# A hybrid decoder layer on 8 cores: w_in kept by blocks, w_up staged from the seventh slot on and cast on GpSimd alone, the last slot reordered

### What is the reference?

```python
def _layer(x, c, C0, n0, m0, buf, pos0, ...):
    sh1, sc1, ga1, sh2, sc2, ga2 = split(silu(c) @ w_ada + b_ada, 6)
    hn = rmsnorm(x, g_pre1) * (1 + sc1) + sh1
    z = hn @ w_in                       # q, k, v, o (512 each), 8 gates, u (512)
    C1, n1, m1, h = mlstm(q, k, v, logsigmoid(fg), ig, C0, n0, m0)   # 4 heads x 128, recurrent
    h = rmsnorm(h, g_head) * sigmoid(o)
    p_out, buf1 = pool_mixer(u, buf, pos0, w_pool, pool_scale)       # windows 2, 4, 8, 16
    x = x + ga1 * rmsnorm(concat(h, p_out) @ w_out, g_post1)
    hn2 = rmsnorm(x, g_pre2) * (1 + sc2) + sh2
    f = square(relu(hn2 @ w_up)) @ w_down       # 1024 -> 4096 -> 1024
    x = x + ga2 * rmsnorm(f, g_post2)
    return x, C1, n1, m1, buf1
```

### What was edited?

w_in is kept as five blocks of 512 columns, each contiguous in SBUF, so that a block of w_up (the same size) fits over one of them and needs only that block's last product in slot 6. Blocks 0 to 4 of w_up go over v, o, q, k, u in this order. Blocks 0 and 1 are loaded and cast in slot 6; the last piece of w_ada is loaded one slot earlier. All casts of w_up and w_down are on GpSimd. Slot 7's order on TensorE, ScalarE and VectorE is written anew, with eight `up` groups of tile 0 in it, whose relu goes through a buffer of its own (`rlE`). The state n is turned on TensorE before it is stored.

```diff
-WIN = (("u", 2056, 2048), ("v", 1024, 1024), ("o", 1536, 1536), ("q", 0, 0), ("k", 512, 512))
+WIN = (("u", 2056, 4), ("v", 1024, 2), ("o", 1536, 3), ("q", 0, 0), ("k", 512, 1))
+UPHOME = (2, 3, 0, 1, 4)
+UPFREE = (("v", 7, 1), ("o", 7, 1), ("qk", 7, 1), ("qk", 7, 3), ("u", 7, 1))
-UP7 = 12
+UP7 = 16
-    w_in_t = sb("w_in_t", [128, 8, 2560], BF16)
+    w_in_t = sb("w_in_t", [128, 5, 8, 512], BF16)
-    wup = [sb(f"wup{b}", [128, 8, 512], BF16, over=base + b * 8192) for b in range(5)]
+    wup = [sb(f"wup{b}", [128, 8, 512], BF16, over=base + UPHOME[b] * 8192) for b in range(5)]
+    rlE = sb("rlE", [128, 2, 512], over=offs["Cb0"]); pto = sb("pto", [16, 512], over=offs["kT"])
-    stage_of.update({n: (x + 2) % 3 for x, n in enumerate(last)})
+    stage_of.update({n: (x + 2) % 3 if x >= 6 else x % 2 for x, n in enumerate(last)})
     def up_free(e, blk):
         if blk < 5:
-            e.wait_ge(*at("full", "u", 7, 1))
+            e.wait_ge(*at("full", *UPFREE[blk]))
...
 # TensorE, slot i of 0 to 6
                 ada(*late[2 * i - 2][1:])
+                if i == 6: ada(*late[11][1:])
...
-            if i:
+            if 1 <= i < 6:
                 ada(*late[2 * i - 1][1:])
...
 # TensorE, slot 7
-        readout(7, 0)
-        wo(6, 0)
-        hT_T(9)
-        readout(7, 1)
-        s_mix()
...
-        up(0, 0, T); up(0, 2, T)
+        up(0, 0, T)
+        wo(6, 0)
+        readout(7, 0)
+        up(0, 2, T)
+        e.wait_ge(*at("upc", 1, 0)); e.wait_ge(*at("upc", 1, 1))
+        up(0, 4, T)
+        readout(7, 1)
         wo(6, 1)
+        hT_T(9)
         hh(7, 0)
-        up(0, 4, T); up(0, 6, T)
+        up(0, 6, T)
         hh(7, 1)
-        s_wo()
+        last_n()
         up(0, 8, T)
+        up(0, 10, T)
+        s_mix()
         wo(7, 0)
+        s_wo()
+        e.wait_ge(*at("upc", 3, 0)); e.wait_ge(*at("upc", 3, 1))
+        up(0, 12, T)
         s_sum(1)
-        up(0, 10, T)
         wo(7, 1)
+        up(0, 14, T)
...
 # ScalarE, slot 7 and the two first MLP tiles: relu and sums in the same new order, and
-        cast_up(3, 1)
-        cast_up(4, 1)
-            if blk < 3:
-                cast_up(5 + blk, 1)
-            else:
-                cast_down((blk - 3) // 2, 1 + 2 * ((blk - 3) % 2))
-        cast_down(2, 3); cast_down(3, 1); cast_down(3, 3)
...
 # GpSimd
+            if i == 6:
+                cast_up(0, 0); cast_up(0, 1)
+            if i:
                 residual("wo", i - 1, 0)
             history(i)
+            if i == 6:
+                cast_up(1, 0); cast_up(1, 1)
             scaled_q(i + 1, 0); scaled_q(i + 1, 1)
             mask(i + 1, 0); mask(i + 1, 1)
         window_sums(7)
+        cast_up(2, 0); cast_up(2, 1)
         residual("wo", 5, 1)
-        cast_up(0, 0); cast_up(0, 1)
+        cast_up(3, 0)
         residual("wo", 6, 0)
-        for blk in range(1, 3):
+        cast_up(3, 1)
+        cast_up(4, 0)
+        residual("wo", 6, 1)
+        cast_up(4, 1)
+        cast_up(5, 0)
+        residual("wo", 7, 0)
+        cast_up(5, 1)
+        residual("wo", 7, 1)
+        for blk in range(6, 8):
             cast_up(blk, 0); cast_up(blk, 1)
...
         for cb in range(4):
-            cast_down(cb, 0); cast_down(cb, 2)
+            for q in range(4):
+                cast_down(cb, q)
...
 # DMA queue: in slot 6 and 7
+            if i == 6:
+                up_piece(0, 0); up_piece(0, 1)
...
+            if i == 6:
+                up_piece(1, 0); up_piece(1, 1)
...
-        up_piece(0, 0); up_piece(0, 1); up_piece(1, 0)
+        up_piece(2, 0); up_piece(2, 1)
         load_xq(6, 0); load_xq(6, 1)
+        up_piece(3, 0)
+        up_piece(3, 1)
...
-        for blk in range(5, 8):
-            up_piece(blk, 0); up_piece(blk, 1)
+        up_piece(7, 0); up_piece(7, 1)
         for cb in range(4):
             for q in range(4):
                 down_piece(cb, q)
```

More of the change, by code:

```diff
@@ L132, in program @@
     base = place["at"]
-    w_in_t = sb("w_in_t", [128, 8, 2560], BF16); w_out_t = sb("w_out_t", [128, 8, D], BF16)
+    w_in_t = sb("w_in_t", [128, 5, 8, 512], BF16); w_out_t = sb("w_out_t", [128, 8, D], BF16)
     early = place["at"]
@@ L262, in down_free @@
     def down_free(e):
-        for ev in (("o_n",), ("o_C",), ("o_pool",), ("o_ps1", 3), ("s_x1",), ("full", "hT", 9, 1), ("st_x1", 7, 0), ("st_x1", 7, 1)):
+        for ev in (("o_n",), ("o_C",), ("o_pool",), ("o_ps1", 3), ("s_x1",), ("full", "hT", 9, 1), ("st_x1", 7, 0), ("st_x1", 7, 1), ("f", 0, UP7 - 2)):
             e.wait_ge(*at(*ev))
@@ L293, in gates, with fm2, tm @@
             ins.then_inc(*sig("pe", "full", "g", i))
-        def fm2(name, i, p, c0):
+        def fm2(name, i, p, blk):
             bk = take(e, name, i, p)
             for h in range(2):
-                c = c0 + (2 * p + h) * 128
+                c = (2 * (p % 2) + h) * 128
                 for k in range(8):
-                    ins = e.matmul(bk[:, h * T:(h + 1) * T], lhsT=w_in_t[:, k, c:c + 128], rhs=hT[:, k, 0:T], start=(k == 0), stop=(k == 7))
+                    ins = e.matmul(bk[:, h * T:(h + 1) * T], lhsT=w_in_t[:, blk, k, c:c + 128], rhs=hT[:, k, 0:T], start=(k == 0), stop=(k == 7))
             ins.then_inc(*sig("pe", "full", name, i, p))
-        def tm(name, i, j, c0):
+        def tm(name, i, j, blk):
             bk = take(e, name, i, j)
             for k in range(8):
-                ins = e.matmul(bk, lhsT=hT[:, k, j * 128:(j + 1) * 128], rhs=w_in_t[:, k, c0:c0 + 512], start=(k == 0), stop=(k == 7))
+                ins = e.matmul(bk, lhsT=hT[:, k, j * 128:(j + 1) * 128], rhs=w_in_t[:, blk, k, :], start=(k == 0), stop=(k == 7))
             ins.then_inc(*sig("pe", "full", name, i, j))
@@ L431, in s_proj @@
                 for h in range(4):
-                    rhs = w_in_t[:, k, 0:2048].rearrange("p (a c) -> p a c", a=4)[:, :, h * 128:(h + 1) * 128]
+                    rhs = w_in_t[:, 0:4, k, h * 128:(h + 1) * 128]
                     ins = e.matmul(bk[32 * h:32 * h + 32, :].rearrange("p (a c) -> p a c", a=4), lhsT=hTs[:, k, :], rhs=rhs,
@@ L438, in s_proj @@
                 for g in range(4):
-                    e.matmul(bk[32 * g:32 * g + 32, 0:128], lhsT=hTs[:, k, :], rhs=w_in_t[:, k, 2048 + g * 128:2048 + (g + 1) * 128],
+                    e.matmul(bk[32 * g:32 * g + 32, 0:128], lhsT=hTs[:, k, :], rhs=w_in_t[:, 4, k, g * 128:(g + 1) * 128],
                              start=(k == 0), stop=(k == 7))
@@ L519, in tensor_program @@
         win_cast(e, "u")
-        fm2("u", 0, 0, 2048); fm2("u", 0, 1, 2048)
+        fm2("u", 0, 0, 4); fm2("u", 0, 1, 4)
         win_cast(e, "v")
-        tm("v", 0, 0, 1024); tm("v", 0, 1, 1024)
+        tm("v", 0, 0, 2); tm("v", 0, 1, 2)
         gt(0)
         win_cast(e, "o")
-        tm("o", 0, 0, 1536); tm("o", 0, 1, 1536)
+        tm("o", 0, 0, 3); tm("o", 0, 1, 3)
         win_cast(e, "q")
@@ L529, in tensor_program @@
         win_cast(e, "k")
-        fm2("qk", 0, 2, 0); fm2("qk", 0, 3, 0)
+        fm2("qk", 0, 2, 1); fm2("qk", 0, 3, 1)
         s_proj()
@@ L540, in tensor_program @@
                 ada(*late[2 * i - 2][1:])
-            tm("v", i + 1, 0, 1024); tm("v", i + 1, 1, 1024)
+                if i == 6: ada(*late[11][1:])
+            tm("v", i + 1, 0, 2); tm("v", i + 1, 1, 2)
             if i == 1:
@@ L550, in tensor_program @@
             if i >= 3: s_qC(4 * i - 11)
-            tm("o", i + 1, 0, 1536); tm("o", i + 1, 1, 1536)
+            tm("o", i + 1, 0, 3); tm("o", i + 1, 1, 3)
             readout(i, 1)
-            if i:
+            if 1 <= i < 6:
                 ada(*late[2 * i - 1][1:])
@@ L557, in tensor_program @@
             if i >= 3: s_qC(4 * i - 10)
-            fm2("qk", i + 1, 2, 0); fm2("qk", i + 1, 3, 0)
+            fm2("qk", i + 1, 2, 1); fm2("qk", i + 1, 3, 1)
             if i == 1: s_hist()
@@ L563, in tensor_program @@
             hh(i, 0)
-            fm2("u", i + 1, 0, 2048); fm2("u", i + 1, 1, 2048)
+            fm2("u", i + 1, 0, 4); fm2("u", i + 1, 1, 4)
             if i >= 3: s_qC(4 * i - 9)
@@ L579, in up, with last_n @@
             ins.then_inc(*sig("pe", "full", "up", t, m))
+        def last_n():
+            bk = take(e, "nT")
+            e.wait_ge(*at("Cst", 7, 1))
+            e.matmul(bk[0:4, 0:128], lhsT=Cst[:, :, 128], rhs=ident[:, :], start=True, stop=True).then_inc(*sig("pe", "full", "nT"))
         front(7)
@@ L623, in tensor_program @@
             if blk == 2:
+                s_hT(1)
+            if blk == 4:
                 spread(5)
-            if blk == 3:
-                s_hT(1)
         for t in range(2):
@@ L686, in cast_win @@
             e.wait_ge(*at("piece", "win", blk, half))
-            c = next(w[2] for w in WIN if w[0] == blk)
+            b = next(w[2] for w in WIN if w[0] == blk)
             src = staged(("win", blk, half), 4)
-            e.activation(out=w_in_t[:, 4 * half:4 * half + 2, c:c + 512], in_=src[:, 0:2, :], func=AF.Copy).then_inc(*sig("act", "win", blk, half, "act"))
```

(121 more changed lines are left out.)

2 lines of the change are left out of this document (removed).

### Where does the old version spend its time?

One profiled execution on the slowest core, in us unless ns is written; L12 is line 12 of the kernel. 1 busy time (PEld: TensorE's weight loads), 2 busy tenths in 40 slices (PEclk: granted clock), 3 DMA queues, 4 the chain that ended last, 5 costly groups with the idle time before them and its releaser, 6 DMA issues.

```text
span 950.3 us, 17797 instructions; the slowest of 8 cores (929.3 to 950.3 us)
## 1 busy us (share of the span) xinstructions
PE 790.7 (83%) x6210; PEld 538.7 (57%) x6210; DVE 383.9 (40%) x720; ACT 382.5 (40%) x785; POOL 213.6 (22%) x193
## 2 busy tenths in 40 slices
PE   0565778988999997838499989999899998998995
PEld 0333454645646755526387877567476583674852
DVE  0141653574465476722341025233343363442511
ACT  2154554756576676422553134234123232141311
POOL 3101280424245244623222030020000000000001
PEclk9877997999999999878699999999999999999998
DMA  8988946759567576677999333001022040120201
GB/s 211 294 257 229 305 137 213 246 98 167 204 211 250 174 235 236 211 141 232 307 290 293 119 109 115 1 25 69 22 78 78 23 136 21 56 79 22 68 1 45
DMA packets 83854, 142.80 MB, mean 150 GB/s; under 512 B 7510, under 2 KB 51222, under 8 KB 82726
## 3 DMA queue, kind: packets, MB, share of 16 engines
q1 hardware_dynamic: 83766, 141.65, 48.9%
HBM read 120.17 MB, written 21.92 MB: 150 GB/s over the span
## 4 chain that ended last, share of the span: by engine, by line
PE 64%; DMA 12%; DVE 6%; issue 5%; ACT 5%; SPq 4%; POOL 2%; another core or an unknown queue 0%; POOLq 0%; DVEq 0%; ACTq 0%
PE ps L577 20%; PE ps L663 18%; PE ps L300 7%; PE ps L637 6%; DMA stg<-w_up 5%; PE ps L306 4%; DMA stg<-w_ada 3%; PE ps L363 3%; DMA stg<-w_out 1%; PE ps L375 1%; ACT junk L682 1%; DVE ftmp L1097 1%; DVE fT L1319 1%; SPq L1667 1%; SPq L1582 1%
## 5 line engine op out<-in xcount | busy, mean ns | idle before, releaser
L663 PE MATMUL ps<-wdn,fT 128*128 128x512 bf16 x768 | 170.9, 384 | 16.4 <-DVE fT L1319 9.3
L663 PEld LDWEIGHTS ps<-wdn,fT 128*128 128x128 bf16 x768 | 75.3, 99 | 110.1 <-issue 23.7
L577 PE MATMUL ps<-hT,wup 128*128 128x256 bf16 (+1 forms) x1024 | 123.5, 284 | 16.8 <-ACT GA L839 8.7
L679 ACT ACTIVATE rl<-ps 128x512 f32<-128x512 f32 (+1 forms) x144 | 79.4, 555 | 125.6 <-PE ps L577 94.4
L1097 DVE SCALAR_TENSOR_TENSOR ftmp<-ps,stat,GA 128x1024 f32<-128x1024 f32 x32 | 41.0, 1282 | 217.3 <-ACT stat L726 217.2
L1440 POOL TENSOR_TENSOR stg<-stg,ftmp 128x1024 f32<-128x1024 f32 x16 | 37.9, 2368 | 388.0 <-DVE ftmp L1097 388.0
L1319 DVE TENSOR_TENSOR fT<-rl 128x512 bf16<-128x512 f32 x112 | 86.3, 786 | 95.6 <-ACT rl L679 95.6
L577 PEld LDWEIGHTS ps<-hT,wup 128*128 128x128 bf16 x1024 | 102.4, 101 | 36.2 <-issue 17.8
L577 PE MATMUL ps<-hTb,wup 128*128 128x256 bf16 x1024 | 116.6, 277 | 0.0
L577 PEld LDWEIGHTS ps<-hTb,wup 128*128 128x128 bf16 x1024 | 101.8, 99 | 14.2
L682 ACT ACTIVATE junk<-ps 128x1024 bf16<-128x1024 f32 x32 | 32.7, 1021 | 186.6 <-PE ps L663 143.2
(11 more groups left out here) (240 smaller groups left out, 906.3 us busy)
## 6 DMA issues: line engine op xcount, KB each, us to landing
stg<-w_ada SPq DMA_DIRECT2D x24, 1024.0 KB, 10.3
stg<-w_up SPq DMA_DIRECT2D x16, 1024.0 KB, 8.8
stg<-w_down SPq DMA_DIRECT2D x16, 1024.0 KB, 7.7
stg<-w_in SPq DMA_DIRECT2D x10, 1024.0 KB, 13.9
xn<-x_p SPq DMA_DIRECT2D x16, 512.0 KB, 7.5
mub<-muscr SPq DMA_DIRECT2D x16, 512.0 KB, 5.7
xq<-x_p SPq DMA_DIRECT2D x16, 512.0 KB, 7.9
x1scr<-xq SPq DMA_DIRECT2D x16, 512.0 KB, 4.7
```

Source lines behind the costliest of these rows:

```text
L577: ins = e.matmul(bk[:, h * T:h * T + n], lhsT=wup[(m + h) // 4][:, k, (m + h) % 4 * 128:((m + h) % 4 + 1) * 128], rhs=hTm(t)[:, k, 0:n], s ...
L663: ins = e.matmul(pv[:, half * 512:(half + 1) * 512], lhsT=fT[0][:, k, j * 128:(j + 1) * 128], rhs=wdn[:, k, half * 512:(half + 1) * 512], ...
L679: e.activation(out=out, in_=src, func=func, **kws_).then_inc(*sig("act", "read", *group))
```

### What were the times without the change?

| | |
|---|---|
| median of the runs | 952.66 us |
| the profiled execution: its own time, span | 951.83 us, 950.3 us |
| TensorE busy | 790.7 us (83%) |
| VectorE, ScalarE, GpSimd busy | 383.9, 382.5, 213.6 us |
| chain that ended last | PE 64%, DMA 12%, of it `stg<-w_up` 5% |
| spans of the 8 cores | 929.3 to 950.3 us |
| granted clock of the 8 cores, mean | 0.94 to 0.95 |
| first and last issue of a w_up piece | 367.6 and 457.7 us |
| first and last issue of a w_down piece | 460.0 and 514.0 us |
| one cast of a piece, GpSimd and ScalarE | 1.89 and 1.91 us |
| casts of w_up: GpSimd, ScalarE | 11, 5 |

### What was expected?

TensorE, with most work but not kept fed from 380 to 504 us, allowed at most 49 us; 23.7 of gaps, about 5 of smaller ones and half of 12 from clock made 34 us: 918 us, 8 in 10 between 902 and 942.

### Faster or slower?

The edit saved 3.0% of the run time.

The changed kernel took 926.86 us (median), the kernel before 956.13 us beside it; their ratio is 0.9703, 95% interval 0.9621 to 0.9784. On another chip, run again, the ratio was 0.9746 (0.9700 to 0.9791). So it is faster by 24 to 29 us. In some executions the cores of one die show a lower granted clock and take longer; every ratio here leaves these executions out, and the medians do not.

A forecast was written before the change was run, and what follows sets the result against it.

The forecast's parts named there:

- ScalarE's casts hold up what stands behind them: Before the w_down products: ScalarE's relu instructions, which free PSUM banks, stand behind its w_up casts, which wait for transfers.
- the two longest gaps: TensorE gaps of 15.0 and 8.7 us between 380 and 504 us; the change was to remove both, 23.7 us.
- Transfers started in slot 6 move the rest forward: Loading starts four pieces earlier, in slot 6; DMA share of 0.81 and 0.54 in the first 60 us leaves room.
- The size, 34 us: Whole gain before the w_down products: 23.7 us of gaps, about 5 us of smaller ones, half of 12 us from clock.
- The clock's part: TensorE from 380 to 504 us: perhaps half of the 12 us lost to the lower granted clock is won back.
- The gaps' part, 28.7 us: TensorE before the w_down products: 23.7 us of the long gaps and about 5 us of smaller ones go.
- eight up groups fill the recurrence's waits: Slot 7 on TensorE: eight instead of six first-tile groups fill the recurrence.
- GpSimd's waits in slot 6 delay the recurrence, the way to no gain: Slot 6's casts hold up slot 7's queries, masks and residuals; about 960 us; within 2% 0.16, slower 0.06.
- Nothing after the w_down products began would change, with w_down's pieces in time: After 504 us nothing changes; w_down's loads, started some 30 us earlier at 284 GB/s, have just enough room.

### Why was the prediction right, and where its steps were not?

The forecast was 918 us, 34 us less than before, and the kernel took 926.86 us, 24 to 29 us less than the kernel before beside it. The direction, the place and the first cause were right; one part of the change was counted that is worth nothing, and one new wait was left out.

**The main cause.** TensorE was held up because engines and the DMA queue that run their programs in order had work waiting for w_up transfers, or for residuals (GpSimd's additions of a projection's output to x), ahead of work that TensorE needed. The change cuts this in two ways, and each alone gives roughly two thirds of the gain: the casts on GpSimd alone in the old order gave a ratio of 0.982 (17 us), and the new order alone, with the casts on both engines and nothing loaded early, 0.980 (19 us). That second kernel holds all the rest of the change: the order of slot 7 on every engine and in the DMA queue, eight up groups in it, the new places of w_up's blocks and the turned store of n. These were not taken apart, but for the store. What the traces show of the DMA queue's order is that the last w_up piece was issued near 435 us in it and near 458 us in the old order, with either division of the casts (444 us in the old order with the turned store alone). Casts and order together give 0.970 to 0.975. They overlap because they remove the same gaps: with the casts alone the 15.0 us gap shrank to 2.3 us; with the new order alone it was gone too: ScalarE cast that block at 405.20 us without waiting, where it had waited 13.83 us before.

**ScalarE's casts hold up what stands behind them: right, but not only relu.** The prediction read the two longest gaps, put down by the profile to VectorE and ScalarE, as relu instructions behind casts that wait for transfers. With all casts on GpSimd and nothing else changed both went. With ScalarE's casts put back into the new kernel, one came back: ScalarE sat 7.9 us until a piece landed and TensorE stopped for 8.2 us. The 15.0 us gap was not held by a relu, though. The instruction that ended it, VectorE's `sA` at 426.60 us, needed the sample rows' root `sst` from ScalarE, which stood behind the cast. ScalarE, then VectorE, in the kernel before:

```profile
421.63 1.91 ACT L952 ACTIVATE wup<-stg 128x2048 bf16<-128x2048 f32 x1 [13.83 <-DMA stg<-w_up]
...
425.47 0.20 ACT L845 ACTIVATE sst<-sst 128x1 f32<-128x1 f32 x1
```

```profile
426.60 0.48 DVE L1218 SCALAR_TENSOR_TENSOR sA<-ps,sst,modS 128x256 f32<-128x256 f32 x1
```

**Transfers started in slot 6 move the rest forward: wrong.** The prediction counted the early start among what makes the gain. With these four loads and their casts moved from slot 6 to behind it, the ratio was 0.971, beside 0.975 of the unchanged kernel on the same chip. The four early pieces only bring TensorE sooner to its next wait, and the last w_up cast began at 447.4 us without them and at 446.0 us with them. Behind slot 6 the DMA queue spent its time waiting for residuals (39.3 us between 365 and 480 us in the kernel after) and for staging buffers that a cast had yet to free (29.4 us for w_up's), so the pace was not set by when loading began.

**The size, 34 us: too large, by a wait that the sum lacked.** The sum took 23.7 us for the two gaps, 5 for smaller ones and 6 for the clock. The clock's part was right: in the kernel before, 87.2 us of busy time between 380 and 504 us held 74.5 us of work at full clock, a loss of 12.7 us; after, 77.85 us between 380 and 480 us held 70.94 us, a loss of 6.9 us. The gaps' part, 28.7 us, was too large: from 365 us to the first w_down product TensorE was idle for 43.8 us before and for 23.5 us after, 20.3 us less.

Missing was a new gap of 10.2 us before tile 7's second readout, with the clock at 0.74 in the stretch from 380 to 420 us. The prediction let eight up groups fill the recurrence's waits, but readout and up groups stand in one order on TensorE, and the readout waits for a longer list on VectorE (pooling, squares, row scalings, the output's scaling) than before. It began 16.1 us after the last product of slot 7's front in the kernel before (388.09 and 371.96 us) and 21.9 us after it in the kernel after. The longest item of the list is the pooling: 8.55 us in a row, on the chain that ended last, where it took 1.4 us in the kernel before. Moving only tile 7's state update forward on VectorE left a wait of 7.8 us.

**GpSimd's waits in slot 6 delay the recurrence, the way to no gain: happened, and cost nothing visible.** GpSimd waited 7.2 us for a piece ahead of the scaled queries of tile 7, whose instructions began at 368.2 us, and at 359.8 us in the kernel without early loads. The last product of slot 7's front began at 370.91 us with them and at 372.00 us without, and the two kernels' times do not differ beyond their intervals.

**Nothing after the w_down products began would change, with w_down's pieces in time: right.** From their start to the end it took 445.8 us before and 445.2 us after, and the 3.5 us that TensorE waited ahead of them in the kernel after ended with VectorE's `fT`, not with a cast of w_down.

**Not seen in the diff: the store of n.** Turning it so that 4 rows are stored instead of 512 single values gave the old kernel 0.9952 (0.9928 to 0.9976) alone, because a w_up piece that took 18.0 us to land beside the old store was what ScalarE, and so TensorE, waited for. In the new order it is worth nothing that was measured: with the single values stored again the new kernel had 0.975, and 0.970 and 0.975 without.

### What carries over to other kernels?

A wait that the profile puts down to the fast instruction of another engine can be that engine's own wait for a transfer a few instructions earlier; look at what stands in its program ahead of it before pricing anything. When a change both moves such work to another engine and reorders it, price them as one gain and not as two, and ask of an earlier transfer whether the next wait behind it ends any sooner. In-order DMA queues count as engines here: a store that waits for a result holds up every load behind it.

### What did the runs show of the hardware?

**VectorE waits out GpSimd's instructions.** The pooling's four instructions on 128x256 f32 took 0.41 us each when GpSimd was idle and 1.6 to 2.6 us each beside its casts and residuals. One kernel shows both, the new one with the loads of slot 6 moved behind it; VectorE first, then GpSimd in the same microseconds:

```profile
376.21 1.60 DVE L1193 SCALAR_TENSOR_TENSOR mixT<-ptA,uext 128x256 bf16<-128x256 f32 x1
377.74 2.56 DVE L1193 SCALAR_TENSOR_TENSOR mixT<-ptB,uext 128x256 bf16<-128x256 f32 x1
380.23 0.41 DVE L1193 SCALAR_TENSOR_TENSOR mixT<-ptA,uext 128x256 bf16<-128x256 f32 x1
380.56 0.41 DVE L1193 SCALAR_TENSOR_TENSOR mixT<-ptB,uext 128x256 bf16<-128x256 f32 x1
```

```profile
373.81 3.73 POOL L1500 CAST wup<-stg 128x2048 bf16<-128x2048 f32 x2
377.51 2.52 POOL L1449 TENSOR_TENSOR xq<-xq,ftmp 128x1024 f32<-128x1024 f32 x1
381.78 1.89 POOL L1500 CAST wup<-stg 128x2048 bf16<-128x2048 f32 x1 [1.76 <-DMA stg<-w_up]
```

The first two end where GpSimd's instruction ends (377.5 and 380.0 us, plus 0.3 us); the last two ran in GpSimd's pause. In the kernel after all four fell beside GpSimd's work and took 8.55 us together, here in the chain that ended last:

```profile
377.76 8.55 DVE mixT L1193 x4
```

The Trainium skill's page "SBUF — State Buffer", section "SBUF: two separate sides", says that a VectorE instruction with two SBUF inputs and a GpSimd instruction that reads SBUF take one shared pair of ports as an exclusive lock, and the one that comes second blocks for the whole instruction of the other; these rows agree.

VectorE's busy time rose from 383.9 to 395.5 us for the same 720 instructions, but moving the casts to GpSimd does not do that by itself. The mean over the eight cores was 384.4 us before, 387.8 us with the casts on GpSimd in the old order, 386.4 us with the new order alone, and 397.3 us with the whole change. It depends on what of VectorE's work the casts fall beside. No run here removed that cost alone, so what it took from the gain stays open.

**Single values in a store.** The store of 4 x 128 values as 512 single values took 12.8 to 24.2 us to land on the cores whose traces have it, and the 1 MB piece issued just ahead of it 18.0 us instead of 9.8 us. Over the eight cores, the longest landing of a staged piece between 385 and 430 us was 12.2 to 20.5 us with the old store in the kernel before, and 10.1 to 14.0 us with the turned store alone. The Trainium skill's page "DMA: Bandwidth & Descriptors", section "Rules for kernel authors", says that a last dimension that is not contiguous becomes one descriptor per element; the packets under 512 B fell from 7510 to 6986 with the turned store alone, as with the whole change, which agrees.
